# The order of VectorE's three pieces of work in slots 3 to 11 of tiles 7 and 8

**Profile.** The page is one execution under the profiler, slowest core; times in us unless marked ns, Lnnn a source line. Parts: engine busy times, 40 slices in busy tenths (PEclk is TensorE's granted clock), DMA queues, the critical chain, the costliest instruction groups (busy, mean ns, idle before and its releaser), DMA issues.

```text
span 3076.1 us, 46376 instructions; the slowest of 8 cores (3050.1 to 3076.1 us)
## 1 busy us (share of the span) xinstructions
PE 2787.5 (91%) x12506; PEld 1273.1 (41%) x12760; DVE 1587.1 (52%) x2299; ACT 1788.3 (58%) x2950; POOL 323.4 (11%) x473
## 2 busy tenths in 40 slices
PE   7899898999999986888978889899999999899997
PEld 3344343444444432333433344344444444444443
DVE  4245655564655559558746646426435425425442
ACT  2245756565666655447557566475585686598321
POOL 1002011110202031031031100000000000000000
PEclk9999999999999998999989999999999999999998
DMA  9995767575666764854753744625535424423664
GB/s 175 225 245 165 211 162 202 150 203 154 179 181 172 190 182 123 198 171 131 192 146 102 220 129 160 190 89 169 162 94 174 137 77 160 135 69 118 197 213 144
DMA packets 180516, 499.65 MB, mean 162 GB/s; under 512 B 24012, under 2 KB 24268, under 8 KB 179192
## 3 DMA queue, kind: packets, MB, share of 16 engines
q1 hardware_dynamic: 153840, 399.62, 41.9%
q0 software_dynamic: 25856, 96.00, 15.4%
q10 hardware_dynamic: 576, 1.05, 0.1%
HBM read 455.70 MB, written 108.27 MB: 183 GB/s over the span
## 4 chain that ended last, share of the span: by engine, by line
PE 62%; DMA 12%; DVE 12%; issue 6%; ACT 5%; POOL 1%; SPq 0%; DVEq 0%; ACTq 0%; another core or an unknown queue 0%; POOLq 0%
PE ps L1197 20%; PE ps L1212 17%; PE ps L1168 7%; PE ps L1177 6%; PE ps L1222 6%; DMA AR<-gu1b 3%; PE ps L1295 3%; DVE AR L1808 3%; DMA AR<-h 2%; DMA AR<-gu 2%; DMA AR<-dn 2%; DVE AR L1655 1%; PE ps L1140 1%; DVE AR L1658 1%; DMA gu1b<-AR 1%
## 5 line engine op out<-in xcount | busy, mean ns | idle before, releaser
L1197 PE MATMUL ps<-AR 128*128 128x512 bf16 x5499 | 1352.2, 384 | 112.0 <-DVE AR L1835 50.6
L1197 PEld LDWEIGHTS ps<-AR 128*128 128x128 bf16 x5632 | 550.5, 99 | 769.4 <-issue 166.1
L1379 ACT ACTIVATE AR<-ps 128x512 bf16<-128x512 f32 (+3 forms) x1152 | 622.4, 565 | 183.4 <-PE ps L1168 141.5
L1212 PE MATMUL ps<-AR 128*128 128x512 bf16 x2739 | 704.7, 381 | 12.2 <-DMA AR<-dn 7.6
L1168 PE MATMUL ps<-AR 96*128 96x512 bf16 (+4 forms) x1152 | 423.1, 367 | 57.7 <-ACT AR L1379 34.3
L1177 PE MATMUL ps<-AR 128*96 128x512 bf16 (+3 forms) x1152 | 422.2, 366 | 15.4 <-DVE AR L1811 15.0
L1212 PEld LDWEIGHTS ps<-AR 128*128 128x128 bf16 x2816 | 274.8, 98 | 327.7 <-issue 23.9
L1835 DVE SCALAR_TENSOR_TENSOR AR<-AR,ps 128x512 f32<-128x512 f32 x198 | 135.8, 686 | 388.0 <-ACT AR L1496 386.2
L1808 DVE RECIPROCAL AR<-ps 32x512 f32<-32x512 f32 x64 | 214.6, 3353 | 207.0 <-PE ps L1177 205.6
L1831 DVE TENSOR_TENSOR AR<-AR,ps 128x512 bf16<-128x512 f32 x154 | 105.4, 685 | 315.5 <-ACT AR L1494 176.8
L1334 ACT ACTIVATE AR<-ps 128x512 f32<-128x512 f32 x192 | 113.9, 593 | 241.8 <-PE ps L1295 118.6
(11 more groups left out here) (138 smaller groups left out, 2210.3 us busy)
## 6 DMA issues: line engine op xcount, KB each, us to landing
AR<-gu2b SPq DMA_DIRECT2D x176, 512.0 KB, 4.2
AR<-gu1b SPq DMA_DIRECT2D x132, 512.0 KB, 6.0
AR<-dn2b SPq DMA_DIRECT2D x128, 352.0 KB, 3.0
AR<-dn1b SPq DMA_DIRECT2D x112, 352.0 KB, 3.6
h<-AR SPq DMA_DIRECT2D x128, 256.0 KB, 4.9
AR<-h SPq DMA_DIRECT2D x128, 256.0 KB, 5.1
AR<-xT SPq DMA_DIRECT2D x116, 256.0 KB, 6.8
AR<-woutb SPq DMA_DIRECT2D x32, 512.0 KB, 4.1
```

Of the source, the lines that this page charges most:

```text
L1197: ins = e.matmul(ps, lhsT=Wv[:, o:o + 128], rhs=XN[kc], start=kc == 0, stop=kc == 7)
L1212: ins = e.matmul(ps, lhsT=Wv[:, o:o + 128], rhs=HID[j], start=j == 0, stop=j == 21)
L1379: e.activation(out=pt(a, t)[:, qlo:T], in_=ps[:, qlo:T], func=AF.Exp, scale=SCALE).then_inc(s_p, 1)
```

**Timings so far.**

| what | value |
|---|---|
| time, median of 3 runs | 3081.72 us (3075.72 to 3307.19) |
| time of the profiled execution | 3077.88 us |
| its span (slowest of 8 cores; the fastest 3050.1) | 3076.1 us |
| PE (TensorE) busy | 2787.5 us, 91% |
| ACT (ScalarE) busy | 1788.3 us, 58% |
| DVE (VectorE) busy | 1587.1 us, 52% |
| the chain that ended last | PE 62%, DMA 12%, DVE 12%, issue 6%, ACT 5% |

**Computes.**

```python
def swiglu(x, w_gate, w_up, w_down):
    return (jax.nn.silu(x @ w_gate) * (x @ w_up)) @ w_down
...
def rg_lru(x, w_a, b_a, w_x, b_x, lam):
...
    log_a = -LRU_C * r * jax.nn.softplus(-lam.astype(jnp.float32))
    a = jnp.exp(log_a)
    mult = jnp.sqrt(-jnp.expm1(2.0 * log_a))
    u = mult * (i * x.astype(jnp.float32))
...
        p = jax.nn.softmax(sc, axis=-1).astype(v.dtype)
        return jnp.einsum('bhqk,bkhd->bqhd', p, v)
...
        f = swiglu(rms_norm(h, g_ffn1_pre[l]), w_ffn1_gate[l], w_ffn1_up[l], w_ffn1_down[l])
        h = h + 0.5 * rms_norm(f, g_ffn1_post[l])
        m = hybrid_mixer(rms_norm(h, g_mix_pre[l]), positions, ...)
        h = h + rms_norm(m, g_mix_post[l])
        f = swiglu(rms_norm(h, g_ffn2_pre[l]), w_ffn2_gate[l], w_ffn2_up[l], w_ffn2_down[l])
        h = h + 0.5 * rms_norm(f, g_ffn2_post[l])
```

**Change tried.** In slots 3 to 11 of passes 7 and 8 (`LATE`) VectorE's program puts `first_part` behind `hidden` and ahead of `normalise`. The programs of the other engines, the banks and the semaphores stay as they are.

```diff
                 for n in range(NF):
                     for s in range(SLOTS):
                         a, t0, t1 = ATT.get((n, s), (0, 0, 0))
-                        if t1 > t0:
+                        behind = n in LATE and 3 <= s < 12
+                        if t1 > t0 and not behind:
                             for i, v in active(n, s):
                                 first_part(i, v)
                         if s < 22:
                             hidden(n, s)
+                            if behind:
+                                for i, v in active(n, s):
+                                    first_part(i, v)
                             normalise_steps(a, range(t0, t1))
```

**Forecast.** TensorE was taken to bound the kernel over the whole span, VectorE in the supposed pass 7 stretch. Minus 8 to 0 us from earlier banks and 0 to plus 12 us from later heads and exponentials made about plus 2: 3083 us, range 3068 to 3098.

**After the run.** Run time went up by 0.57%.

The changed kernel takes 3100.84 us (median of 7 runs, 3092.46 to 3493.77); the kernel before, run beside it, took 3081.72 us (7 runs). The ratio is 1.0057, with a 95% interval of 1.0041 to 1.0073.

A forecast was written before the change was run, and what follows sets the result against it.

The forecast's parts named there:

- small surplus, plus 2 us: Whole kernel: earlier gate banks against later heads and exponentials were to leave it about 2 us slower in all.
- Where VectorE has no gap, a turn of the same three pieces takes the same time in either order: Slots 3 to 11 of pass 7, full part: reordering mixer's step, gate's products and head's normalisation was to change nothing.
- 75.54 of 87 us: VectorE's busy time in what the prediction took for slots 3 to 11 of pass 7, nearly all without a gap.
- 0 to plus 12 us from later heads and exponentials: Changed slots: head's normalisation starts later and ScalarE's step ahead of its exponentials gets inputs later, costing 0 to 12 us.
- 0 to minus 8 us from earlier banks: Changed slots with a long mixer's step: the gate's banks come free earlier, saving 0 to 8 us.
- The waiting up product that it quoted (1.61 us): Supposed pass 8: VectorE waits in the slot for the up product, 1.61 us once; mixer's step no longer fills such waits.
- Half of TensorE's idle time given back, 3066 us, as the other side: Last slots, longest mixer's steps: earlier gate products let TensorE run ahead, returning half of 31 us idle, giving 3066 us.

**Why the prediction was wrong.**

The prediction was about no change, 3083 us with a range of 3068 to 3098 us; 3100.84 us was measured. The direction of its small surplus, plus 2 us, was right, and that was in part luck, as the sum was made on the wrong stretches (below). The size was not: 17.4 us in the two changed stretches, slot 2 to slot 16 of passes 7 and 8.

**The main cause.** Putting `first_part` (the mixer's step) behind `hidden` (the products that free the gate's bank) on VectorE makes ScalarE's next `first_part` wait for it, and in ScalarE's program the exponentials and the gate activation stand behind that. TensorE then waits for exponentials (34.3 us before, 58.5 us after, over the whole kernel; 7.3 and 31.8 us from slot 2 to slot 13 of the two passes) and VectorE for ScalarE's gate activation (7.2 to 15.8 us in pass 8 and 3.1 to 9.5 us in pass 7). Moving the parts of ScalarE's program that wait for VectorE's `first_part` behind its exponentials cut this way: with VectorE in the changed order TensorE's waits for exponentials fell from 31.8 to 1.4 us, and the change then cost 9.3 us in the two stretches instead of 17.4. Two runs with VectorE's `first_part` put last, behind `normalise` too, show it more strongly: with ScalarE as it was the kernel was 1.96% slower than before, with ScalarE's parts moved 0.39%. That second pair also shows that the late heads are not the main cause, since there the heads come earlier than in the changed kernel and it is slower.

**"Where VectorE has no gap, a turn of the same three pieces takes the same time in either order": the step that failed.** It took the absence of gaps as given, and called 75.54 of 87 us nearly gapless, though 11.5 us of that stretch were gaps. What kept them small was the order: `first_part` filled time in which VectorE would wait for the gate activation, and it fed ScalarE for the next slot. Between the gate products of slots 2 and 13 VectorE worked 87 us before and after, but the stretch grew from 97.7 to 103.9 us in pass 7 and from 102.1 to 113.3 us in pass 8 on the slowest cores.

**"0 to plus 12 us from later heads and exponentials": mis-sized.** In the two passes TensorE's waits for exponentials grew by 24.5 us and those for heads by 9.4 us, 33.9 us together. The prediction named the first way (ScalarE's next step, ahead of its exponentials, gets its inputs later) and gave it too little. A wait of ScalarE of 1.05 us for the convolution became 5.40 us. The heads' part was the smaller, from 13.4 to 22.8 us, and most of it was the wait of the output projection for the last head (2.3 us before, 10.7 us after). That wait was worth little: with slot 11 alone put back in the old order it was 2.7 us, and 2.4 us came back. With ScalarE's parts moved behind the exponentials TensorE waited 40.6 us for heads, so more of this wait stood behind the first.

**"0 to minus 8 us from earlier banks": too small.** TensorE's waits for the gate's banks fell from 50.6 to 30.8 us over the kernel, 19.8 us. Most of that is in pass 7, in waits like this one of the kernel before, from the gate product of slot 2 to that of slot 13:

```profile
PE ps L1197 <- DVE AR L1835: 18.9, 5, 6.3
```

In the same stretch of the changed kernel it is 1.2 us. The waits fit the difference between the passes: pass 7, where 17.7 us of such waits went, lost only 4.2 us of the 17.4, and pass 8, which had 2.4 us of them, lost 13.2 us. The prediction didn't see this, since it read the wrong stretches: it took pass 8 for pass 7 and the beginning of pass 9 for pass 8, and so priced a stretch that the change doesn't touch and left out the one with the most to gain. The waiting up product that it quoted (1.61 us) belonged to pass 9; in pass 8 such waits did grow, from 1.3 to 5.2 us.

**Half of TensorE's idle time given back, 3066 us, as the other side:** not so. The banks did come earlier, and the time went into the next wait.

**Still open:** how the 17.4 us divide. With ScalarE's parts moved, the change costs 9.3 us by the stretches instead of 17.4, but taking the first wait away lengthens the waits for heads, and the edit also saves two table loads of 1.28 us in each pass. The 9.3 us that are left are not shown to be the heads': with the heads put ahead of `first_part` as well, TensorE waited only 5.6 us for them, and the two stretches were 7.5 us longer than with the heads behind it, not shorter.

**What to carry to other kernels.**

Before an engine's work is put in another order, list for each moved piece who on the other engines waits for it and what stands behind that waiter in its own program: a small step that feeds an in-order engine can be more urgent than a product that frees a bank. An engine without gaps is not proof that its order is free; the order may be what closes the gaps. And tie a stretch of the trace to the loop's index by a line that only it runs, before any number is read from it.

**What the runs showed of the hardware.**

In pass 8 the granted clock of TensorE fell as its idle time grew, though the arithmetic was the same. Its mean from slot 2 to slot 13 was 0.95 of full speed before (82.70 of 102.10 us busy), 0.91 in the changed kernel (85.72 of 113.30 us) and 0.82 with `first_part` put last (95.21 of 142.50 us), in each case mostly at the upper of its two levels. The same 128x512 matmul of the gate and up products took 386, 404 and 425 ns there in the mean. So part of the loss in pass 8 is that the matmuls themselves ran longer. In pass 7 it is not: there the clock was 0.90 before and 0.89 after, and that matmul took 417 and 402 ns.

A table load of ScalarE cost its 1.28 us and no more. Kernel after, ScalarE in order of time, at a place where it waits for nobody:

```profile
1396.67 1.55 ACT L1379 ACTIVATE AR<-ps 128x512 bf16<-128x512 f32 x3
1398.24 1.28 ACT L1496 ACT_TABLE_LOAD   x1
1399.54 0.60 ACT L1496 ACTIVATE AR<-ps 128x512 f32<-128x512 f32 x1
```

The load starts 0.02 us after the activations ahead of it end, and the next activation 0.02 us after the load. The Trainium skill, "ScalarE: Activation LUTs", section "What ACT_TABLE_LOAD costs", gives about 1283 ns for the load, which the trace bears out, and a further drain of about 1380 ns with every switch to another set of functions. Here there is no such gap on either side of the load; for this kernel the measurement decides, and a saved switch is counted as 1.28 us.
